# Moving the decay exponents ahead of attention and re-ordering the hand-over to the level loop in a two-layer transformer kernel

## The diff under test

The differences of all levels are taken right after the scan that makes `decay_sum`, at the fifth panel of the input projection, with one subtraction for each level, and so with mixed signs; ScalarE takes the absolute value before the exponential of the negative. The splits of VectorE are moved: one from the fifth panel to the first unit, one from the sixth unit to the fifth, one in the level loop a step earlier. GpSimd scales the gate before it clears parity 0 of `qk`, and no longer after. The dilated output is normalised inside the level loop after the second combine, and no longer before the loop. TensorE's filler chunks are regrouped: the same chunks, some a step earlier.

```diff
--- before.py
+++ after.py
@@ -618,13 +618,13 @@
                 pool.wait_ge(scores_ready, UNITS * l + 1)
                 clear(1)
                 power(POWERS * l, slice(0, 8))
-                pool.wait_ge(pv_done, UNITS * (l + 1))
-                clear(0)
                 pool.wait_ge(gate_silu, l + 1)
                 for t in range(T):
                     gate = h[:, t, C_G:C_RANK].rearrange("p (h k) -> p h k", h=CH)
                     pool.tensor_tensor(gate, gate, g_c[:, l, :].unsqueeze(1).to_broadcast([P, CH, CV]), ALU.mult)\
                         .then_inc(gate_scaled, 1)
+                pool.wait_ge(pv_done, UNITS * (l + 1))
+                clear(0)
                 for t in range(T):
                     power(POWERS * l + 1 + t, slice(4 * t, 4 * t + 4))
                 for n in range(3 * T):
@@ -796,8 +796,10 @@
                     ins.then_inc(turn_taken, 1)
                     if u in (0, 4, 6):
                         take_piece(l, (0, None, None, None, 2, None, 4)[u])
+                    if u == 4:
+                        act.wait_ge(dec_diff, l + 1)
+                        done(act.activation(dec, dec, ACT.Abs))
                     if u == 5:
-                        act.wait_ge(dec_diff, l + 1)
                         act.activation(dec, dec, ACT.Exp, scale=-1.0).then_inc(dec_exp, 1)
                     if u in (2, 3, 5):
                         split_high(1)
@@ -1109,17 +1111,9 @@
             def level_exponents(v):
                 half = (P // 2) >> v
                 sums_v = decay_sum[:, :, :, :].rearrange("p a t s -> p (a t s)").rearrange("p (n w) -> p n w", w=2 * half)
-                into = dec[:, v, :].rearrange("p (n w) -> p n w", w=2 * half)
-                middle = sums_v[:, :, half - 1:half].to_broadcast([P, S // half, half])
-                dve.tensor_tensor(into[:, :, 0:half], sums_v[:, :, 0:half], middle, ALU.subtract)
-                dve.tensor_tensor(into[:, :, half:2 * half], middle, sums_v[:, :, half:2 * half], ALU.subtract)
-
-            def cross_exponents():
-
-                d7 = dec[:, 7, :].rearrange("p (a t s) -> p a t s", a=2, t=T)
-                dve.tensor_tensor(d7[:, :, 0, :], decay_sum[:, :, 0, :],
-                                  decay_sum[:, :, 0, P - 1:P].to_broadcast([P, 2, P]), ALU.subtract)
-                done(dve.tensor_scalar(d7[:, :, 1, :], decay_sum[:, :, 1, :], -1.0, None, ALU.mult))
+                dve.tensor_tensor(dec[:, v, :].rearrange("p (n w) -> p n w", w=2 * half), sums_v,
+                                  sums_v[:, :, half - 1:half].to_broadcast([P, 2 * S // (2 * half), 2 * half]),
+                                  ALU.subtract)
 
             for l in range(DEPTH):
                 lam_init = 0.8 - 0.6 * math.exp(-0.3 * l)
@@ -1132,14 +1126,12 @@
                     if l == 0 and n == 1:
                         turn_split(TURN["mem"], high=memT_hi, low=memT_lo)
                     if n < IN_P - 2:
+                        split_low(2)
+                    if n == 4:
                         split_low(1)
                     if n == 1:
                         dve.wait_ge(wr_high, l + 1)
                         dve.tensor_tensor(wr_lo, w_rank[:, l, :, :], wr_hi.bitcast(F32), ALU.subtract).then_inc(wr_ready, 1)
-                    if n < IN_P - 2:
-                        split_low(1)
-                    if n == 4:
-                        split_low(1)
                     if l == 0 and n == 1:
                         dve.wait_ge(const_in, 16 * CONSTS)
                     if n == 1:
@@ -1182,7 +1174,13 @@
                                 ins = dve.tensor_tensor_scan(decay_sum[:, pair, t, :], ones, tr[:, 14 + pair, t * P:(t + 1) * P],
                                                              0.0, ALU.mult, ALU.add)
                         done(ins)
-                        split_low(1)
+                        for v in range(LEVELS):
+                            level_exponents(v)
+                        d7 = dec[:, 7, :].rearrange("p (a t s) -> p a t s", a=2, t=T)
+                        dve.tensor_tensor(d7[:, :, 0, :], decay_sum[:, :, 0, :],
+                                          decay_sum[:, :, 0, P - 1:P].to_broadcast([P, 2, P]), ALU.subtract)
+                        done(dve.tensor_copy(d7[:, :, 1, :], decay_sum[:, :, 1, :]))
+                        dve.sem_inc(dec_diff, 1)
                 for r in (1, 3, 5):
                     b = r % 4
                     dve.wait_ge(tr_psum[b], (l if b == 3 else 2 * l + r // 4) + 1)
@@ -1241,19 +1239,13 @@
                         masked_max(u + 1)
                     if u < 4:
                         difference(u)
-                    if u == 1:
+                    if u < 2:
                         split_low(1)
-                    if u == 2:
-                        for v in range(2):
-                            level_exponents(v)
                     if u == 3:
                         take_piece(l, 1)
                         split_low(1)
                     if u == 4:
-                        for v in range(2, LEVELS):
-                            level_exponents(v)
-                        cross_exponents()
-                        dve.sem_inc(dec_diff, 1)
+                        split_low(1)
                     if u == 6:
                         take_piece(l, 3)
 
@@ -1332,14 +1323,15 @@
                 products(1)
                 split_low(1)
                 dve.wait_ge(pv_done, UNITS * (l + 1))
-                dilated_output()
-                dve.sem_inc(dilated_taken, 1)
                 for s in range(LEVELS + 1):
                     if s + 2 < GSTEPS:
                         products(s + 2)
                     combine(s)
-                    if s == 2:
+                    if s == 1:
                         split_low(1)
+                    if s == 1:
+                        dilated_output()
+                        dve.sem_inc(dilated_taken, 1)
                 split_low(1)
                 for t in range(T):
                     dve.wait_ge(gla_square, T * l + t + 1)
@@ -1955,7 +1947,7 @@
                         piece(l, 2, range(0, 4))
                     elif u == 4:
                         piece(l, 2, range(6, 8))
-                        piece(l, 3, range(0, 1))
+                        piece(l, 3, range(0, 2))
                     elif u == 5:
                         piece(l, 3, range(4, 7))
                     if u + 2 < UNITS:
@@ -1969,13 +1961,14 @@
                     elif u == 3:
                         piece(l, 2, range(4, 5))
                     elif u == 4:
-                        piece(l, 3, range(1, 2))
+                        piece(l, 3, range(2, 3))
                     elif u == 5:
                         piece(l, 3, range(7, 8))
+                        piece(l, 4, range(0, 1))
                     else:
-                        piece(l, 4, range(2, 6))
+                        piece(l, 4, range(2, 7))
                     turn_probs(u)
-                    piece(l, (0, 1, 1, 2, 3, 4, 4)[u], ((7,), (3,), (7,), (5,), (2, 3), (0, 1), (6, 7))[u])
+                    piece(l, (0, 1, 1, 2, 3, 4, 4)[u], ((7,), (3,), (7,), (5,), (3,), (1,), (7,))[u])
                     values(u)
 
                 pe.wait_ge(score_taken, 4 * UNITS * (l + 1))
@@ -2009,19 +2002,21 @@
                                                 qk[r, s % 2, 0, pair * P:(pair + 1) * P], start=True, stop=True)
                     ins.then_inc(level_scores, 1)
                     if s == 0:
-                        piece(l, 5, range(0, 3))
-                    elif s <= 3:
-                        piece(l, 5, range(s + 2, s + 3))
+                        piece(l, 5, range(0, 4))
+                    elif s <= 2:
+                        piece(l, 5, range(2 * s + 2, 2 * s + 4))
+                    elif s == 3:
+                        piece(l, 6, range(0, 2))
                     elif s == 4:
-                        piece(l, 5, range(6, 8))
-                        piece(l, 6, range(0, 2))
-                    elif s <= 6:
-                        piece(l, 6, range(s - 3, s - 2))
+                        piece(l, 6, range(2, 3))
+                    elif s == 5:
+                        piece(l, 6, range(3, 5))
+                    elif s == 6:
+                        piece(l, 6, range(5, 6))
                     elif s == 7:
-                        piece(l, 6, range(4, 6))
+                        piece(l, 6, range(6, 8))
                     else:
-                        piece(l, 6, range(6, 8))
-                        piece(l, 7, range(0, 1))
+                        piece(l, 7, range(0, 2))
                 pe.wait_ge(level_taken, (LEVELS + 1) * (l + 1))
                 for t in range(T):
                     pe.wait_ge(kv_act, KV_ACT * l + 4 + t)
@@ -2036,7 +2031,7 @@
                             ins = pe.matmul(o, stx[:, pair, hp, :], h[:, 0, v0:v0 + CV], start=False, stop=True)
```

(2 more changed lines are left out.)

## The computation

```python
h = x @ w_in
oa = diff_attention(qa, ka, va, lam, lam_init, diff_g)      # 4 heads, difference of two softmaxes, RMS norm
ob = dilated_attention(qb, kb, vb)                          # 6 heads
log_a = jax.nn.log_sigmoid((rc @ gla_wa2 + gla_ba)) / C_GATE_TAU
oc = gla_chunked(qc, kc, vc, log_a)                         # 4 heads
oc = rms_norm(oc, gla_g) * jax.nn.silu(gc)
return jnp.concatenate([oa, ob, oc], axis=-1) @ w_out

def gla_chunked(q, k, v, log_a):
    q = q * dk ** -0.5
    b = jnp.cumsum(log_a, axis=3)
    diff = b[:, :, :, :, None, :] - b[:, :, :, None, :, :]
    decay = jnp.exp(jnp.where(causal[:, :, None], diff, NEG_INF))
    scores = jnp.einsum('bhnid,bhnjd,bhnijd->bhnij', q, k, decay)
    o_intra = jnp.einsum('bhnij,bhnjv->bhniv', scores, v)
    ...
```

## Baseline

| | |
|---|---|
| time before, median of 3 (lowest to highest) | 1716.39 us (1716.27 to 1716.58) |
| time of the profiled execution | 1716.58 us |
| its span | 1714.7 us |
| mean granted TensorE clock | 0.998 |
| TensorE matmul busy | 1686.6 us (98%) |
| TensorE weight load busy | 1399.8 us (82%) |
| VectorE busy | 1367.5 us (80%) |
| ScalarE busy | 1041.5 us (61%) |
| GpSimd busy | 22.8 us (1%) |

### Its profile

One profiled execution on the slowest core, in us unless ns is written; L12 is line 12 of the kernel. 1 busy time (PEld: TensorE's weight loads), 2 busy tenths in 40 slices (PEclk: granted clock), 3 DMA queues, 4 the chain that ended last, 5 costly groups with the idle time before them and its releaser, 6 DMA issues.

```text
span 1714.7 us, 22318 instructions
## 1 busy us (share of the span) xinstructions
PE 1686.6 (98%) x8318; PEld 1399.8 (82%) x8318; DVE 1367.5 (80%) x1269; ACT 1041.5 (61%) x917; POOL 22.8 (1%) x33
## 2 busy tenths in 40 slices
PE   9999999999999999999999999999999999999996
PEld 7887888888888788878888888888888888888885
DVE  4788766445668885899898898898998997997996
ACT  5565344434346444576777677776776776777774
POOL 0001000000000100000000000000000000000000
PEclk9999999999999999999999999999999999999999
DMA  8523445546453244799999999999999999999991
GB/s 300 172 91 129 163 137 203 178 153 228 141 198 135 99 172 147 252 368 386 338 371 368 336 372 352 351 370 355 344 365 349 365 367 333 368 368 336 371 369 71
DMA packets 208890, 466.04 MB, mean 272 GB/s; under 512 B 14112, under 2 KB 16960, under 8 KB 208832
## 3 DMA queue, kind: packets, MB, share of 16 engines
q1 hardware_dynamic: 208416, 465.20, 75.7%
q10 hardware_dynamic: 416, 0.04, 0.0%
HBM read 464.17 MB, written 1.05 MB: 271 GB/s over the span
## 4 chain that ended last, share of the span: by engine, by line
PE 90%; DVE 7%; issue 1%; DMA 1%; ACT 1%; DVEq 0%; SPq 0%; ACTq 0%
PE ps L2311 51%; PE ps L1744 22%; PE ps L2164 4%; DVE w_lo L1062 2%; PE ps L2284 2%; PE ps L1787 2%; PE ps L1783 2%; PE ps L2293 1%; PE ps L1704 1%; PE ps L2084 1%; PE ps L2065 1%; DVE qk L1308 1%; PE ps L1939 1%; DVE late L1202 1%; DVE ring_r L1050 1%
## 5 line engine op out<-in xcount | busy, mean ns | idle before, releaser
L1062 DVE TENSOR_TENSOR w_lo<-ring,w_hi 128x2048 fp32r<-128x2048 f32 x336 | 765.9, 2288 | 108.7 <-ACT w_hi L716 105.8
L716 ACT CAST w_hi<-ring 128x2048 fp32r<-128x2048 f32 x336 | 640.3, 1908 | 264.1 <-PE ps L2311 262.0
L2311 PE MATMUL ps<-w_hi,xe_hi 128*128 128x512 f32 x896 | 243.8, 394 | 0.2 <-DVE xe_lo L1566 0.2
L2311 PE MATMUL ps<-w_lo,xe_hi 128*128 128x512 f32 x896 | 240.5, 390 | 0.6 <-DVE w_lo L1062 0.6
L2311 PE MATMUL ps<-w_hi,xe_lo 128*128 128x512 f32 x896 | 240.1, 390 | 0.0
L2311 PEld LDWEIGHTS ps<-w_lo,xe_hi 128*128 128x128 f32 x896 | 167.8, 188 | 37.8 <-DVE w_lo L1062 2.7
L2311 PEld LDWEIGHTS ps<-w_hi,xe_lo 128*128 128x128 f32 x896 | 168.2, 188 | 35.7
L1744 PE MATMUL ps<-ring_r,xT_r 128*128 128x512 f32 (+1 forms) x736 | 194.4, 392 | 1.6 <-ACT ring_r L683 1.0
L2311 PEld LDWEIGHTS ps<-w_hi,xe_hi 128*128 128x128 f32 x896 | 165.2, 188 | 32.4 <-DVE xe_lo L1566 0.3
L1744 PEld LDWEIGHTS ps<-ring_r,xT_r 128*128 128x128 f32 x736 | 135.4, 189 | 33.8 <-DVE late_r L1041 1.7
L2311 PE MATMUL ps<-w_hi,he_hi 128*128 128x512 f32 x448 | 141.7, 397 | 0.0
(11 more groups left out here) (310 smaller groups left out, 1957.5 us busy)
## 6 DMA issues: line engine op xcount, KB each, us to landing
ring<-in_moe_w_dram SPq DMA_DIRECT2D x336, 1024.0 KB, 5.6
ring<-in_ffd_w_dram SPq DMA_DIRECT2D x31, 1024.0 KB, 5.2
ring<-in_w_in_dram SPq DMA_DIRECT2D x23, 1024.0 KB, 5.4
ring<-in_xa_wkv_dram SPq DMA_DIRECT2D x16, 1024.0 KB, 5.1
ring<-in_w_out_dram SPq DMA_DIRECT2D x8, 1024.0 KB, 5.0
ring<-in_xa_wq_dram SPq DMA_DIRECT2D x8, 1024.0 KB, 5.0
ring<-in_xa_wo_dram SPq DMA_DIRECT2D x8, 1024.0 KB, 5.0
ring<-in_ffd_w_dram SPq DMA_DIRECT2D x4, 512.0 KB, 3.5
```

Of the source, the lines that this page charges most:

```text
L716: act.copy(w_hi[:, q % SPLIT_SLOTS, :], ring[:, RAW_ORDER[q % RAW_SLOTS], :]).then_inc(hi_ready, 1)
L1062: dve.tensor_tensor(w_lo[:, q % SPLIT_SLOTS, :], ring[:, RAW_ORDER[q % RAW_SLOTS], :], w_hi[:, q % SPLIT_SLOTS, :].bitcast(F32), ALU.subtr ...
L2311: ins = pe.matmul(ps[:, bank, :], xs[:, k, :], w[:, c, cols], start=(first and m == 0), stop=(last and m == 2))
```

## Expected

TensorE, nearly always busy in both layers' mixer, was taken to lose time only where it waits; about 1 us in attention and 1 us in the loop, twice, made 4 us: 1720.4 us, range 1713.5 to 1724.5.

## Timing with the edit

The kernel now needs 0.63% more time.

| | before | changed |
|---|---|---|
| time, median (lowest to highest), 4 runs each | 1716.43 us (1716.27 to 1716.58) | 1727.21 us (1726.89 to 1728.69) |
| span of the profiled execution | 1714.7 us | 1725.8 us |
| mean granted TensorE clock | 0.998 | 0.995 |

The changed kernel is slower by 10.8 us: ratio 1.0063, 95% interval 1.0051 to 1.0076. The forecast was slower by 4 us (1720.4 us), within 1713.5 to 1724.5 us.

What follows compares the result with a forecast made beforehand.

Steps and rivals of the forecast that it cites:

- The chain at the hand-over: Hand-over to level loop: clearing waits behind gate products, second level's products start about 141.75 not 138.65, last combine about 161.9.
- what the loop's delay costs TensorE: Level loop: last combine moves from 158.87 to about 161.9; some 2 us are slack, about 1 us lost per layer.
- the sum ahead of the loop: Attention part, per layer: 2 to 2.5 us of new TensorE waits against 1.35 us saved, about 1 us lost.
- the exponents in the place of a split: Before the attention: exponents of about 5 us replace one 2.3 us split, part of 2 to 2.5 us new waits.
- the split between the first units: Early attention units: one 2.3 us split now between softmax steps, part of 2 to 2.5 us new waits per layer.
- the values' wait of 1.35 us: Attention: the copy releasing values comes earlier, so TensorE's waits there, 2.7 us over both layers, should vanish.
- The absolute value: ScalarE: the added absolute value should mostly fill idle time.
- The strongest way to the other side: Filler hides early units' waits, regrouped chunks the loop's delay; 2.7 us and some loop waits won: 1712.5 us; faster 0.13.

## Afterwards

### Why the prediction was wrong: the direction held, the sizes did not, and three costs were missing

**The main cause.** The kernel became slower by 10.8 us (1716.43 to 1727.21 us) because two moves at the hand-over to the level loop put more on VectorE's path through the loop than TensorE's filler covers. With GpSimd's clearing put back ahead of the gate products and the dilated output put back ahead of the loop, and all else as changed, the kernel took 1720.59 us, 4.0 us above before: 6.8 us hang on these two. Alone, the clearing put back won 2.8 us and the dilated output put back 4.2 us. The second part of the loss lies ahead of the loop: with the exponents, the splits, the order at the rank weights and the attention's filler put back and the hand-over as changed, the kernel took 1722.36 us, which wins 5.0 us.

**The chain at the hand-over was read rightly.** The prediction said that the clearing now waits for two gate products, that the second level's products start about 3 us later, that they escape the overlap with the gate products, and that the loop's last combine comes about 3 us later. In the trace VectorE idled 4.89 us for GpSimd, the products took 0.85 us instead of 2.43 us, and the last combine ended at 165.61 us instead of 158.87 us, 6.7 us later, of which 4.0 us were TensorE's lag at the loop's start and 2.75 us the loop's own.

On the overlap, the Trainium skill (SBUF — State Buffer, "SBUF: two separate sides") says that a VectorE operation with two inputs in SBUF and a GpSimd operation that reads SBUF exclude each other for the length of an instruction. The traces agree in kind: beside the gate products the same two instructions of VectorE took 2.43 us (before), 1.97 us (both moves put back) or 1.58 us (the clearing put back), and 0.85 us without them.

**First step that failed: what the loop's delay costs TensorE.** The prediction compared the last combine with the first use of its result, found some 2 us slack there and charged about 1 us per layer. But TensorE ran dry in the middle: split and dilated output, 3.8 us of VectorE from 149.88 to 153.6 us, stand between two combines, and TensorE waited 3.11 us ahead of level 4, with 1.6 us of filler left over at the end. With the clearing put back that wait was 2.24 us, with the dilated output put back 1.56 us, with both 0.84 us. A second cost was not foreseen at all, as the prediction held that time is lost only where TensorE waits: after that wait the granted clock fell (0.67 between 156 and 160 us) and the next eleven matmuls took 1.4 us longer. Together the loop took 2.4 to 2.5 us per layer more (26.21 and 26.62 us instead of 23.80 and 24.15 us). Part of the price is hidden in that number: with both moves put back the loop takes 22.64 us, with one filler chunk more in it, since the regrouped filler, and the split a step earlier, cover waits that the kernel before had. The two moves thus cost 3.6 us per layer (3.4 us by the times), and the rest of what changed in the loop gave 1.2 us back.

**Second step that failed: the sum ahead of the loop.** The prediction set 2 to 2.5 us of new waits against 1.35 us saved, about 1 us lost per layer; the traces show 2.7 us. The terms that it named were close: the exponents in the place of a split cost 0.9 us while the heads are turned, the split between the first units 1.5 us, and the values' wait of 1.35 us went. The saving was smaller, as 0.37 us of another wait stand in its place. Two terms it did not have:

- The attention's filler was regrouped so that one chunk, not two, stands between the turned probabilities and the values of the last three units. TensorE then waits for ScalarE's copies, three times 0.37 us per layer. With that grouping put back and the absolute value kept, the waits fell from 1.1 to 0.2 us per layer, TensorE's way from the first turning of heads to the loop was 1.4 us shorter, and the kernel took 1725.38 us.
- In the first layer's projection a split of 2.3 us moved ahead of the rank weights' subtraction. TensorE waited 1.13 us for that at 48.73 us, and no wait stands there in the kernel before. The wait is there in all six traces with this order (1.13 to 1.14 us) and in none of the two without it; the order was not put back alone. VectorE's lines in the changed kernel:

```profile
46.09 2.28 DVE L1052 TENSOR_TENSOR ring_r<-ring,ring_r 128x2048 fp32r<-128x2048 f32 x1
48.29 0.29 DVE L1134 TENSOR_TENSOR wr_split<-w_rank,wr_split 128x128 fp32r<-128x128 f32 x1
```

**The absolute value** on ScalarE (3.64 us) filled an idle stretch, as the prediction had it. With the exponents undone, and the absolute value with them, TensorE's waits for the copies of the sixth and seventh units stayed at 0.38 and 0.37 us.

**The strongest way to the other side** (filler hides the new waits, and the 2.7 us of the values' waits are won: 1712.5 us, which lies below the forecast's own range) came true in part: those 2.7 us were won (less the 0.37 us per layer of another wait at the same instruction), and the loop without the two moves was 1.2 us shorter per layer. Both were outweighed.

What stays open: the undone parts sum to 11.8 us, against 10.8 us in the times. The 21 executions of the changed kernel on record lie between 1725.84 and 1728.95 us, the nine of the kernel with the part ahead of the loop undone between 1720.54 and 1723.19 us. Falls of the clock at changing places, each worth about 1.5 us in the traces, are a likely reason, but this was not tested; the record speaks for it, as of those nine the five with a mean granted clock of 0.995 took 1722.36 us or more and the four with 0.996 took 1722.02 us or less. The loop's own filler was never put back, so whether its old grouping would have covered the two moves better is not shown.

### What to carry to other kernels

Where one engine is busy throughout and fills its waits with other work, a delay of the engine that feeds it is to be followed step by step through the loop, with the filler that is left at each step. Slack at the loop's end does not pay for a gap in its middle. Before work is moved off a path, ask what that path would otherwise wait for: with the late clearing the dilated output ran in time that VectorE spent waiting when it stood ahead of the loop, and cost 4.2 us when it stood between two combines. TensorE can also lose time where it does not wait, at its lower clock. A re-ordering of instructions that looks neutral (a clearing behind two products, a split ahead of a small subtraction, one filler chunk less behind a transpose) is priced by who waits for the instruction that now comes second.

### What the runs showed of the hardware that was not expected

After TensorE's wait of 3.1 us in the loop, the granted clock fell in both layers of the changed kernel, and eight matmuls took 2.05 us instead of 1.13 us (in the second layer 2.04 us, one step later). With the part ahead of the loop undone, the same wait of 3.11 us was followed by a granted clock of 1.00 and 1.13 us in both layers' loops, while the clock fell in that run's second layer in the attention units (0.83 between 567 and 577 us), about 1.5 us, with no wait over 1.35 us in the ten microseconds before. With the clearing alone put back, the two layers' loops had waits of 2.24 and 2.23 us, and the clock fell behind the second only. So the same wait cost 3.1 us or 4.5 us, and in these traces the length of a wait alone does not tell whether the clock falls.
